# One MLP activation step moved from VectorE to ScalarE, and eight query tiles moved into the attention stage

## The chip, the cores and the metric

The kernel runs on one core of a Trainium2 chip. The metric is the device time of one execution in microseconds. The five engines run their own instruction queues in order and meet through semaphores: TensorE (PE: matmuls, with PEld for its weight loads), VectorE (DVE), ScalarE (ACT), GpSimd (POOL, here mostly the issuer of reshuffling transfers) and SyncE (SP, here the issuer of all weight loads).

## What is computed

A two-layer trunk on 256 tokens of width 2048, float32. Layer 0 is a Mamba-2 mixer and an MLP; layer 1 is differential attention (keys and values made from layer 0's output) and an MLP. What matters here is the MLP and the normalised inputs of the attention projections:

```python
def sq_relu_mlp(h, w_up, w_down):
    return jnp.square(jax.nn.relu(h @ w_up)) @ w_down

# reference(), layer 1:
k, v = shared_kv(h, kv_norm_w, w_kv, k_norm_w)          # rms_norm(h, kv_norm_w) @ w_kv
h = h + diff_attention(rms_norm(h, attn_norm_w[j]), k, v, w_q[j], ...)
h = h + sq_relu_mlp(rms_norm(h, mlp_norm_w[l]), w_up[l], w_down[l])
```

w_up is 2048 x 8192 and w_down 8192 x 2048.

## The kernel before

**Pieces.** All weights stream from memory in pieces of 128 x 1024 (512 KB). SP loads a piece, ScalarE copies it into a rounded first part (`w_hi`), VectorE subtracts to get the remainder (`w_lo`), and TensorE multiplies three times: first part by first part, remainder by first part, first part by the stationary remainder. Rings of four buffers hold the raw piece, the first part and the remainder: the first part of piece n+4 waits until TensorE has used piece n, and the raw load of a piece waits for a remainder four loads earlier. An ordinary piece is 12 matmuls of 512 columns. Where the order of the engines matters it is written out by hand: every engine runs the same loop over pieces, and other steps stand behind a piece's own step at fixed places of the loop.

**The MLP** (function `mlp`, once for each engine, called for both layers) goes through four chunks c of 2048 inner columns, and each chunk through four pairs p of 512-column halves: p = 0 and 1 make the four up halves u = 0 to 3, p = 2 and 3 the four down halves. A pair has 19 pieces: 7 "forms" of 6 matmuls each, alternating with ordinary pieces (a Strassen-like scheme that saves one product in eight), and then six ordinary pieces, 13 to 18. The first pair of chunk 0 is 16 ordinary pieces without forms. VectorE prepares the forms (`t1_t3`, `t2`, `t4`), puts them together (`add_forms`, behind piece 12 or so), and adds a finished half from PSUM to them (`add_half`, L1582) into one of two buffers, `sums[0]` for even and `sums[1]` for odd halves. The first half of a pair is added behind piece 15 of the pair, the second behind piece 2 or 3 of the next pair.

**From an up half to the down product.** `square` (L1680, VectorE) makes max(x, 0) * x of the added half in place; `turn_up` (L1538, VectorE) transposes blocks of 32 into a buffer; POOL (`spread`, L2026 and L2031) sends that out to memory and back in four transfers, which turns the blocks into channel order in `channels` (two buffers, used in turn); ScalarE (`up_hi`) and VectorE (`up_lo`) make the stationary first part and remainder. `spread` takes its calls in order; before the four transfers back of call n it waits until `turned_lo` has counted n-2, since then the channel buffer is free.

**From a residual block to the stationary tiles.** The same path serves the four 512-column blocks of the residual stream: `add_down` updates the block, `turn_resid` transposes it, `spread` reshuffles it, `resid_hi` (L1052, ScalarE) and `resid_lo` (L1551, VectorE) make the tiles, four instructions for each list of norm weights. For the attention stage the list `to_att` has two entries: key and value tiles (region RA) and query tiles (region RC). Before the change, in the last pair (c = 3, p = 3) of layer 0's MLP, the tiles of block 0 are made behind piece 12 and those of block 1 behind piece 15, eight on either engine; block 2 is added and turned behind piece 15, and its tiles are made behind piece 2 of the attention stage; block 3 follows there.

**The attention stage** (function `pair`, first turn) multiplies keys and values first: pieces 0 to 5 are one product over channels 0 to 1535 (tile index kt = 0, 2, ... 10), pieces 6 to 11 the other, pieces 12 and 13 the first of the query product, and so on. TensorE waits for `turned_lo` where a new block of four tiles begins. Its weight parts are L890 (ScalarE) and L1297 (VectorE) there, its matmuls L514 to L516; in the MLP they are L1081 and L1603 for ordinary pieces with matmuls L689 to L691, and L1091 and L1609 for forms with L715 to L717.

Of the kernel before, what the change touches and what calls it, by code (L numbers as in the profile page):

```python
# [20 lines left out]
ACT = mybir.ActivationFunctionType  # L21
# [38 lines left out]
T_OUT, T_MLP0, T_MLP0_END, T_WO, T_MLP1 = 0, 4, 20, 24, 28  # L60
# [159 lines left out]
def trunk(nc, x, mlp_norm_w, w_up, w_down, ssm_norm_w, ssm_w_in, ssm_conv_w, ssm_conv_b, ssm_dt_bias,  # L220
# [3 lines left out]
    with ctx:  # L224
# [264 lines left out]
        def _(pe):  # L489
# [319 lines left out]
            def pair(j, first):  # L809
                pos = Pos(ATT0, j, PER_PAIR)  # L810
                for i in range(PER_PAIR):
                    m, kt = LATE_ORDER[i] if first else (i // 8, 2 * (i % 8))
                    if first:
                        if i == 0:
                            pe.wait_ge(sem("resid_added"), R_WO - 1)
                        if m == 0 and kt == 12:
                            pe.wait_ge(sem("kv_lo"), 1)
                        elif m == 0 and kt % 4 == 0 or m == 2 and kt == 12:
                            pe.wait_ge(sem("turned_lo"), T_MLP0_END + 1 + kt // 4)
                        if m == 2 and kt == 0:  # L820
                            pe.wait_ge(sem("resid_added"), R_WO)
                    else:
                        if i == 0:
                            wait(pe, sem("o_lo"), j - 1)
                        if i == 8:
                            pe.wait_ge(sem("k_read"), j)
                        if i == 16:
                            pe.wait_ge(sem("q_read"), j)
                    ps, region = ((aux[0], RA), (acc[0], RA), (acc[1], RC))[m]
                    piece(pos, i, ps, NB, region + kt, kt == 0, kt == KT - 2)  # L830
                    if not first:
                        if i == 4:
                            turn_q(j - 1)
                        if i == 7:
                            scores_a(j - 1)
                        if i == 9:
                            pe.wait_ge(sem("v_read"), j + 1)
                            scores_b(j - 1)
                        if i == 15:
                            turn_p(j - 1)  # L840
                        if i == 16:
                            apply_p(j - 1)
                        if i == 20:
                            turn_o(j - 1)
# [33 lines left out]
        def _(act_e):  # L878
            a = act_e
# [191 lines left out]
            def mlp(layer, base, load0, R, T, T_carry, before, after):  # L1071
# [27 lines left out]
                def fresh_relu(u):  # L1099
# [3 lines left out]
                    a.wait_ge(sem("h_squared"), squared[0])  # L1103
                    a.activation(sums[u], halves[u][:, :, :], ACT.Relu).then_inc(sem("relu_made"), 1)

                def up_hi(c, u):
                    a.wait_ge(sem("spread"), c * 256 + (T + u + 1) * 64)
                    a.activation(st[:, RB + 4 * u:RB + 4 * u + 4, 0, :].rearrange("p k (b i) -> p k b i", i=32),
                                 channel_tiles[(T + u + 1) % 2], ACT.Copy).then_inc(sem("turned_hi"), 1)
# [7 lines left out]
                for c in range(4):  # L1117
                    for p, (at, units) in enumerate(chunk_pairs(c)):
                        start = base + chunk_start(c) + at
                        made = 15 * layer + formed(c, p)  # L1120
                        fresh = c == 0 and p == 0
                        for j, (what, half, kt) in enumerate(units):
                            if what == "d":
                                direct_hi(start + j)
                            else:
                                form_hi(start + j, what, made)
                            if fresh:
                                if j == 2:
                                    resid_hi(2, T - 1, before)
                                if j == 4:  # L1130
                                    resid_squares(3, R)
                                if j == 10:
                                    resid_hi(3, T, before)
                                if j == 12:
                                    sums_hi(0, 1, sums[1])
                                continue
                            late = c == 0 and p == 1
                            if p == 1:
                                if late and j in (1, 3):
                                    fresh_relu(j // 2)  # L1140
                                if j == (8 if late else 7):
                                    up_hi(c, 0)
                                if j == (10 if late else 9):
                                    sums_hi(4, 2 + c, sums[0])
                                if j == 14:
                                    up_hi(c, 1)
                            if p == 2:
                                if j == 6:
                                    up_hi(c, 2)
                                if j == 14:  # L1150
                                    up_hi(c, 3)
                            if p == 3 and c == 3 and after is not None:
                                if j in (3, 6, 16):
                                    resid_squares({3: 0, 6: 1, 16: 2}[j], R + 12 + {3: 1, 6: 2, 16: 3}[j])
                                if j in (12, 15):
                                    resid_hi(j // 15, T_carry + j // 15 + 1, after)
                            if j == (12 if late else 11 if p == 1 else 9):
                                if p == 3 and c == 3 and after is not None:
                                    a.wait_ge(sem("h_squared"), squared[0])
                                free, n = (("resid_added", R + 4 * c - 1), ("sums_lo", 5 * layer + 2 + c),  # L1160
                                           ("turned", c * 4 + T + 3), ("resid_added", R + 4 * c + 1))[p]
                                first_form(start, made, free, n)
# [55 lines left out]
            def pair(j, first):  # L1218
                pos = Pos(ATT0, j, PER_PAIR)
                for i in range(PER_PAIR):  # L1220
                    hi(pos, i)
                    if first and i == 2:
                        resid_hi(2, T_MLP0_END + 3, to_att)
                    if first and i == 4:
# [65 lines left out]
        def _(v):  # L1290
# [252 lines left out]
                v.wait_ge(sem("resid_added"), added)  # L1543
                turn(h[:, :, n * NB:(n + 1) * NB], turned, turned % 2)

            def resid_lo(n, turned, targets, ready="turned_hi", signal="turned_lo"):
                v.wait_ge(sem(ready), turned if ready == "turned_hi" else 1)
                for region, w in targets:
                    for i in range(4):
                        kt = region + 4 * n + i  # L1550
                        ins = v.scalar_tensor_tensor(squares(st[:, kt, 1, :]), channel_tiles[turned % 2][:, i], param(w + 4 * n + i),  # L1551
                                                     squares(st[:, kt, 0, :].bitcast(F32)), ALU.mult, ALU.subtract)
                ins.then_inc(sem(signal), 1)
# [39 lines left out]
            def mlp(layer, base, load0, R, T, T_carry, before, after, prev, squared):  # L1593
# [97 lines left out]
                for c in range(4):  # L1691
                    for p, (at, units) in enumerate(chunk_pairs(c)):
# [4 lines left out]
                        for j, (what, half, kt) in enumerate(units):  # L1697
# [30 lines left out]
                            if p == 1:  # L1728
# [2 lines left out]
                                    turn_up(c, j // 2)  # L1731
                                if not late and j == 3:
                                    add_half(layer, 1, start - 1)
                                    square(c, 1)
                                if not late and j == 5:
                                    turn_up(c, 1)
                                if j == (8 if late else 7):
# [16 lines left out]
                            if p == 3:  # L1754
                                if j in (1, 3):
                                    add_down(layer, c, j // 2, R, start - 3 + j)
                                if carry and j in (2, 5):
                                    turn_resid(j // 3, R + 13 + j // 3, T_carry + j // 3 + 1)
                                if carry and j in (12, 15):
                                    resid_lo(j // 15, T_carry + j // 15 + 1, after)  # L1760
                            if j == (13 if late else 12 if p == 1 else 10):
                                add_forms(start, made)
                            if j == 15:
                                if p < 2:
                                    add_half(layer, 0, start + 11)
                                    square(c, 2 * p)
                                if p == 3:
                                    add_down(layer, c, 2, R, start + 11)
                                    if carry:
# [61 lines left out]
            def pair(j, first):  # L1831
                pos = Pos(ATT0, j, PER_PAIR)
                for i in range(PER_PAIR):
                    lo(pos, i)
                    if first and i == 2:
                        resid_lo(2, T_MLP0_END + 3, to_att)
                    if first and i == 3:
                        add_down(0, 3, 3, R_MLP0, ATT0 - 1)
                        turn_resid(3, R_WO, T_MLP0_END + 4)
                    if first and i == 14:  # L1840
                        resid_lo(3, T_MLP0_END + 4, to_att[:1], "kv_hi", "kv_lo")
                    if first and i == 18:
                        resid_lo(3, T_MLP0_END + 4, to_att[1:])
                    if first and i == 6:
# [252 lines left out]
```

## Time and profile before

| | us |
|---|---|
| median of 3 runs (2435.06 to 2437.08) | 2435.22 |
| profiled execution | 2436.56 |
| span of the profiled execution, first to last instruction | 2434.8 |
| TensorE matmuls busy | 2409.7 |
| VectorE busy | 1936.6 |
| ScalarE busy | 1285.5 |

The mean granted clock of TensorE is 0.997. A matmul of 512 columns is recorded as 0.39 us long, but the next one starts 0.23 us after it, so that 12 take 2.72 us. In a timeline row the first number is the start from the span's beginning in us, the second the busy time of the row, xN the number of instructions merged in it, and the bracket the engine's idle time ahead of it and who ended that.

### The profile page before, as it was taken

What the parts mean: (1) busy time and instruction counts of PE and PEld (TensorE: products, weight loads), DVE (VectorE), ACT (ScalarE), POOL (GpSimd) and SP (SyncE); (2) the same over time, 40 slices, a digit from 0 to 9 for tenths busy, and PEclk for the clock granted to TensorE, in tenths of its full rate; (3) what the DMA queues carried; (4) which work ended last, traced back from release to release, by engine and by line L of the source; (5) the groups of instructions that cost most, each with busy time, mean ns of one, the idle gap of its engine ahead of it and who ended that gap; (6) DMA issues with size and microseconds to landing.
All of it is one profiled execution on the core that took longest, in us unless ns stands there. A gap on an engine that the chain in (4) does not pass through costs nothing.

```text
span 2434.8 us, 31244 instructions
## 1 busy us (share of the span) xinstructions
PE 2409.7 (99%) x11503; PEld 2005.9 (82%) x11503; DVE 1936.6 (80%) x2107; ACT 1285.5 (53%) x1544; POOL 259.9 (11%) x394
## 2 busy tenths in 40 slices
PE   8999999999999999999999999999999999999999
PEld 7888888888888888888888788888888888888887
DVE  5788888875579788888899666666688898898897
ACT  5555665554455455455545555555555545455453
POOL 1011111111001011000011111101201010010010
PEclk9999999999999999999999999999999999999999
DMA  7777777767778668577677666555887676677684
GB/s 207 225 226 225 230 226 225 231 215 235 222 237 256 209 212 262 182 232 227 210 242 228 201 209 187 181 178 182 254 262 223 209 241 216 224 230 222 196 254 160
DMA packets 288111, 535.35 MB, mean 220 GB/s; under 512 B 22319, under 2 KB 55441, under 8 KB 286977
## 3 DMA queue, kind: packets, MB, share of 16 engines
q1 hardware_dynamic: 264736, 457.87, 59.5%
q0 software_dynamic: 22976, 75.91, 10.8%
q8 instruction: 68, 1.11, 0.2%
q14 instruction: 43, 0.34, 0.0%
q10 hardware_dynamic: 288, 0.11, 0.0%
HBM read 498.09 MB, written 35.72 MB: 219 GB/s over the span
## 4 chain that ended last, share of the span: by engine, by line
PE 63%; issue 26%; DMA 5%; DVE 4%; POOL 2%; ACT 1%; SPq 0%; POOLq 0%; ACTq 0%
PE acc L514 9%; PE acc L516 9%; PE acc L515 9%; PE acc L689 7%; PE acc L691 7%; PE acc L690 7%; DMA spread<-work 4%; POOL work L2031 2%; PE aux L514 2%; PE aux L516 2%; PE aux L515 2%; PE aux L531 1%; PE aux L530 1%; PE aux L529 1%; PE aux L715 1%
## 5 line engine op out<-in xcount | busy, mean ns | idle before, releaser
L1081 ACT ACTIVATE w_hi<-w_raw 128x1024 fp32r<-128x1024 f32 x392 | 414.9, 1060 | 508.1 <-PE acc L691 386.5
L1297 DVE TENSOR_TENSOR w_lo<-w_raw,w_hi 128x1024 fp32r<-128x1024 f32 x353 | 427.9, 1220 | 240.9 <-ACT w_hi L890 240.4
L689 PE MATMUL acc<-w_hi,stationary 128*128 128x512 f32 x1564 | 610.9, 391 | 7.0 <-DVE w_lo L1603 7.0
L690 PE MATMUL acc<-w_lo,stationary 128*128 128x512 f32 x1564 | 609.3, 390 | 0.0
L691 PE MATMUL acc<-w_hi,stationary 128*128 128x512 f32 x1564 | 609.1, 389 | 0.0
L1603 DVE TENSOR_TENSOR w_lo<-w_raw,w_hi 128x1024 fp32r<-128x1024 f32 x392 | 475.6, 1219 | 127.1 <-ACT w_hi L1081 122.2
L890 ACT ACTIVATE w_hi<-w_raw 128x1024 fp32r<-128x1024 f32 x353 | 370.3, 1058 | 312.8 <-PE acc L516 156.8
L514 PE MATMUL acc<-w_hi,stationary 128*128 128x512 f32 x960 | 379.4, 395 | 0.0
L516 PE MATMUL acc<-w_hi,stationary 128*128 128x512 f32 x960 | 374.0, 390 | 0.0
L515 PE MATMUL acc<-w_lo,stationary 128*128 128x512 f32 x960 | 373.8, 389 | 0.0
L689 PEld LDWEIGHTS acc<-w_hi,stationary 128*128 128x128 f32 x1564 | 293.9, 188 | 73.7 <-DVE w_lo L1603 12.9
L691 PEld LDWEIGHTS acc<-w_hi,stationary 128*128 128x128 f32 x1564 | 294.0, 188 | 61.6
L690 PEld LDWEIGHTS acc<-w_lo,stationary 128*128 128x128 f32 x1564 | 294.0, 188 | 60.4
L1091 ACT ACTIVATE w_hi<-work 128x1024 fp32r<-128x1024 f32 x210 | 222.7, 1061 | 123.9 <-PE acc L691 78.2
L1609 DVE TENSOR_TENSOR w_lo<-work,w_hi 128x1024 fp32r<-128x1024 f32 x210 | 255.6, 1217 | 38.1 <-ACT w_hi L1091 37.9
L516 PEld LDWEIGHTS acc<-w_hi,stationary 128*128 128x128 f32 x960 | 180.2, 188 | 38.0
L514 PEld LDWEIGHTS acc<-w_hi,stationary 128*128 128x128 f32 x960 | 180.3, 188 | 36.6
L515 PEld LDWEIGHTS acc<-w_lo,stationary 128*128 128x128 f32 x960 | 180.4, 188 | 36.2
L2026 POOL DMA_DIRECT2D spread<-work x44 | 31.8, 723 | 1148.6 <-DVE work L1538 935.8
L514 PE MATMUL aux<-w_hi,stationary 128*128 128x512 f32 x320 | 125.5, 392 | 3.1 <-DVE w_lo L1297 3.1
L515 PE MATMUL aux<-w_lo,stationary 128*128 128x512 f32 x320 | 125.2, 391 | 0.0
L516 PE MATMUL aux<-w_hi,stationary 128*128 128x512 f32 x320 | 125.2, 391 | 0.0
(244 smaller groups left out, 2873.3 us busy)
## 6 DMA issues: line engine op xcount, KB each, us to landing
w_raw<-in_w_up SPq DMA_DIRECT2D x200, 512.0 KB
w_raw<-in_w_down SPq DMA_DIRECT2D x192, 512.0 KB
w_raw<-in_ssm_w_in SPq DMA_DIRECT2D x129, 512.0 KB
w_raw<-in_ssm_w_out SPq DMA_DIRECT2D x64, 512.0 KB
work<-in_w_down SPq DMA_DIRECT2D x64, 512.0 KB
w_raw<-in_w_kv SPq DMA_DIRECT2D x64, 512.0 KB
work<-in_w_up SPq DMA_DIRECT2D x56, 512.0 KB
spread<-work POOLq DMA_DIRECT2D x44, 512.0 KB, 4.2
```

The costliest lines, as they stand in the source:

```text
L514: pe.matmul(o, xh, hi[:, k], start=start, stop=False)
L515: pe.matmul(o, xh, lo[:, k], start=False, stop=False)
L516: mm = pe.matmul(o, xl, hi[:, k], start=False, stop=stop)
L689: pe.matmul(o, xh, hi[:, k], start=starts[t] and k == 0, stop=False)
L690: pe.matmul(o, xh, lo[:, k], start=False, stop=False)
L691: mm = pe.matmul(o, xl, hi[:, k], start=False, stop=last and k == 1)
L890: a.activation(whi[:, pos.slot(off), :], raw[:, pos.raw_slot(off), :], ACT.Copy).then_inc(sem("hi_made"), 1)
L1081: a.activation(whi[:, unit % RING, :], raw[:, slot, :], ACT.Copy).then_inc(sem("hi_made"), 1)
L1091: a.activation(whi[:, unit % RING, :], quad[:, i, :], ACT.Copy).then_inc(sem("hi_made"), 1)
L1297: v.tensor_tensor(wlo[:, s, :], raw[:, pos.raw_slot(off), :], whi[:, s, :].bitcast(F32), ALU.subtract).then_inc(sem("lo_made"), 1)
L1603: v.tensor_tensor(wlo[:, s, :], raw[:, slot, :], whi[:, s, :].bitcast(F32), ALU.subtract).then_inc(sem("lo_made"), 1)
L1609: v.tensor_tensor(wlo[:, s, :], quad[:, form_buffer[form], :], whi[:, s, :].bitcast(F32), ALU.subtract).then_inc(sem("lo_made"), 1)
```

## The change

Of the four up halves of a chunk, the second (except in chunk 0, where it is made in another way from the first pair) and the third are made non-negative and squared by ScalarE, in two instructions (`relu`, behind pieces 4 and 16 of pair 1), where VectorE did it in one (`square`, behind pieces 3 and 15). The first and fourth stay on VectorE. And in the last pair of layer 0's MLP both engines make only the key and value tiles of blocks 0 and 1, counted by semaphores of their own (`kv_hi`, `kv_lo`); their query tiles are made behind pieces 0 and 1 of the attention stage and counted by `turned_hi` and `turned_lo`. TensorE's waits follow that.

```diff
@@ tensor engine, attention stage, first turn
-                        if m == 0 and kt == 12:
-                            pe.wait_ge(sem("kv_lo"), 1)
-                        elif m == 0 and kt % 4 == 0 or m == 2 and kt == 12:
+                        if m == 0 and kt in (0, 4, 12):
+                            pe.wait_ge(sem("kv_lo"), {0: 1, 4: 2, 12: 3}[kt])
+                        elif (m == 0 or m == 2) and kt % 4 == 0:
                             pe.wait_ge(sem("turned_lo"), T_MLP0_END + 1 + kt // 4)
@@ scalar engine, mlp
+                def relu(c, u):
+
+                    n = 7 * layer + 2 * c + u - 1
+                    a.wait_ge(sem("half_read"), 2 * U + 8 * c + u + 1)
+                    a.activation(sums[u % 2], sums[u % 2], ACT.Relu).then_inc(sem("rectified"), 1)
+                    a.wait_ge(sem("rectified"), n)
+                    a.activation(sums[u % 2], sums[u % 2], ACT.Square).then_inc(sem("up_made"), 1)
+
...
+                                if not late and j == 4:
+                                    relu(c, 1)
                                 if j == 14:
                                     up_hi(c, 1)
+                                if j == 16:
+                                    relu(c, 2)
...
                                 if j in (12, 15):
-                                    resid_hi(j // 15, T_carry + j // 15 + 1, after)
+                                    resid_hi(j // 15, T_carry + j // 15 + 1, after[:1], "kv_hi")
@@ scalar engine, attention stage
                     hi(pos, i)
+                    if first and i < 2:
+                        resid_hi(i, T_MLP0_END + i + 1, to_att[1:])
                     if first and i == 2:
                         resid_hi(2, T_MLP0_END + 3, to_att)
@@ vector engine
-            def resid_lo(n, turned, targets, ready="turned_hi", signal="turned_lo"):
-                v.wait_ge(sem(ready), turned if ready == "turned_hi" else 1)
+            def resid_lo(n, turned, targets, ready=None, signal="turned_lo"):
+                v.wait_ge(sem(ready[0] if ready else "turned_hi"), ready[1] if ready else turned)
@@ vector engine, mlp
                                 if not late and j == 3:
                                     add_half(layer, 1, start - 1)
-                                    square(c, 1)
                                 if not late and j == 5:
                                     turn_up(c, 1)
...
                                 if carry and j in (12, 15):
-                                    resid_lo(j // 15, T_carry + j // 15 + 1, after)
+                                    resid_lo(j // 15, T_carry + j // 15 + 1, after[:1], ("kv_hi", j // 15 + 1), "kv_lo")
...
                                 if p < 2:
                                     add_half(layer, 0, start + 11)
-                                    square(c, 2 * p)
+                                    if p == 0:
+                                        square(c, 0)
@@ vector engine, attention stage
                     lo(pos, i)
+                    if first and i < 2:
+                        resid_lo(i, T_MLP0_END + i + 1, to_att[1:])
                     if first and i == 2:
                         resid_lo(2, T_MLP0_END + 3, to_att)
...
-                        resid_lo(3, T_MLP0_END + 4, to_att[:1], "kv_hi", "kv_lo")
+                        resid_lo(3, T_MLP0_END + 4, to_att[:1], ("kv_hi", 3), "kv_lo")
```

In `mlp`, `late` is true in pair 1 of chunk 0 alone, `carry` in the last pair of layer 0.

## Rows read from the trace of the kernel before

**Rows 1.** The page, engines: busy us, share of the span, instructions.

```profile
PE 2409.7 (99%) x11503; PEld 2005.9 (82%) x11503; DVE 1936.6 (80%) x2107; ACT 1285.5 (53%) x1544; POOL 259.9 (11%) x394
```

**Rows 2.** Waits of TensorE, whole span: total us, times, longest us.

```profile
PE acc L689 <- DVE w_lo L1603: 7.0, 8, 2.2
...
PE aux L514 <- DVE w_lo L1297: 3.1, 2, 2.7
```

**Rows 3.** Timeline of TensorE, layer 0, chunk 1, pair 1, pieces 12 and 13.

```profile
918.65 0.39 PE L717 MATMUL acc<-w_hi,stationary 128*128 128x512 f32 x1
919.75 0.50 PE L689 MATMUL acc<-w_hi,stationary 128*128 128x512 f32 x1 [0.71 <-DVE w_lo L1603]
```

**Rows 4.** Timeline of VectorE, same pair, pieces 3 to 13.

```profile
896.38 1.22 DVE L1582 TENSOR_TENSOR work<-acc,work 128x1024 f32<-128x1024 f32 x1
897.63 1.22 DVE L1680 SCALAR_TENSOR_TENSOR work<-work 128x1024 f32<-128x1024 f32 x1
898.78 1.22 DVE L1609 TENSOR_TENSOR w_lo<-work,w_hi 128x1024 fp32r<-128x1024 f32 x1
899.91 1.22 DVE L1603 TENSOR_TENSOR w_lo<-w_raw,w_hi 128x1024 fp32r<-128x1024 f32 x1
...
914.56 1.23 DVE L1609 TENSOR_TENSOR w_lo<-work,w_hi 128x1024 fp32r<-128x1024 f32 x1 [0.54 <-ACT w_hi L1091]
...
918.47 2.36 DVE L1603 TENSOR_TENSOR w_lo<-w_raw,w_hi 128x1024 fp32r<-128x1024 f32 x2
```

**Rows 5.** Timeline of ScalarE, same pair, pieces 4 and 5.

```profile
894.37 1.06 ACT L1091 ACTIVATE w_hi<-work 128x1024 fp32r<-128x1024 f32 x1 [0.30 <-PE aux L717]
897.09 1.06 ACT L1081 ACTIVATE w_hi<-w_raw 128x1024 fp32r<-128x1024 f32 x1 [1.66 <-PE acc L691]
```

**Rows 6.** Groups by line, ScalarE, whole span: count | busy us, mean ns | idle before.

```profile
L1108 ACT ACTIVATE stationary<-work 128x1024 fp32r<-128x1024 f32 x32 | 33.5, 1046 | 1.1 <-DMA work<-spread 1.1
...
L1104 ACT ACTIVATE work<-acc 128x1024 f32<-128x1024 f32 x4 | 4.0, 1006 | 0.0
...
L900 ACT ACT_TABLE_LOAD x1 | 1.3, 1283 | 3.5 <-issue 3.5
```

**Rows 7.** Timeline of VectorE, chunk 1, pair 2: fourth half added, piece 4's remainder.

```profile
936.45 1.22 DVE L1582 TENSOR_TENSOR work<-acc,work 128x1024 f32<-128x1024 f32 x1 [0.34 <-PE acc L691]
...
942.28 1.18 DVE L1609 TENSOR_TENSOR w_lo<-work,w_hi 128x1024 fp32r<-128x1024 f32 x1
```

**Rows 8.** Timeline of TensorE, same pair: the first matmul of piece 4.

```profile
944.40 0.39 PE L715 MATMUL aux<-w_hi,stationary 128*128 128x512 f32 x1
```

**Rows 9.** Timeline of VectorE, last pair of layer 0's MLP into the attention stage.

```profile
1348.07 3.25 DVE L1551 SCALAR_TENSOR_TENSOR stationary<-work,params,stationary 128x256 fp32r<-128x256 f32 x8
...
1353.94 1.25 DVE L1538 STREAM_TRANSPOSE work<-resid 128x1024 f32<-128x1024 f32 x1
1355.12 3.50 DVE L1603 TENSOR_TENSOR w_lo<-w_raw,w_hi 128x1024 fp32r<-128x1024 f32 x3
...
1372.81 3.26 DVE L1551 SCALAR_TENSOR_TENSOR stationary<-work,params,stationary 128x256 fp32r<-128x256 f32 x8 [6.70 <-ACT stationary L1052]
1375.99 1.22 DVE L1297 TENSOR_TENSOR w_lo<-w_raw,w_hi 128x1024 fp32r<-128x1024 f32 x1
...
1380.99 3.51 DVE L1297 TENSOR_TENSOR w_lo<-w_raw,w_hi 128x1024 fp32r<-128x1024 f32 x3
```

**Rows 10.** Timeline of ScalarE, attention stage: first parts of block 2's tiles.

```profile
1369.47 3.31 ACT L1052 ACTIVATE stationary<-work,params 128x256 fp32r<-128x256 f32 x8 [4.61 <-DMA work<-spread]
```

**Rows 11.** Timeline of POOL: block 2's transfers, out and back.

```profile
1355.48 0.72 POOL L2026 DMA_DIRECT2D spread<-work  x1 [19.08 <-DVE work L1538]
1359.56 2.33 POOL L2031 DMA_DIRECT2D work<-spread  x4 [3.35 <-DMA spread<-work]
```

**Rows 12.** Transfers by line: count, KB each, median us from issue to landing.

```profile
work<-spread POOLq DMA_DIRECT2D x176, 128.0 KB, 4.8
```

**Rows 13.** Busy time by stretch: us, PE, PEld, DVE, ACT, POOL, clock, DMA, GB/s.

```profile
1377.50:1381.50 4.00, 4.00 (x12) 2.92 (x11) 3.93 (x5) 1.68 (x5) 0.14 (x1) 0.59 0.41 133
```

## The prediction

> **What bounds the kernel now.** I read the engine totals first: TensorE's matmuls cover 99% of the span [rows 1], so only its waits can be won, and any new wait is paid in full. Next the waits of TensorE alone, sorted by what it waited for: one kind is behind VectorE's weight remainders in the two MLPs, eight times, 7.0 us, the longest 2.2; another behind the same step in the attention stage, twice, 3.1 us, the longest 2.7 [rows 2]. Then the timelines of TensorE, VectorE and ScalarE around these places. Six of the eight are one pattern: the second column pair (the pair that takes over an up half from the pair before) of chunks 1 to 3 in either layer, piece 13. The next matmul there starts 1.10 us after the one before it, where 0.23 is the usual step [rows 3], and right behind the end of that piece's remainder, 918.47 + 1.23 = 919.70 [rows 4]. VectorE works without a break from piece 3's remainder up to piece 13's; its only gap is 0.54 us at piece 12, and that is ScalarE waiting on VectorE in turn [rows 4]. So in these pairs VectorE's queue, in order, sets TensorE's time. The remaining long waits lie where layer 0's MLP goes over into the attention stage: there the remainder of piece 16 of the last pair comes late, and later piece 3 of the attention stage [rows 2, 9].
>
> **Part 1: the second up half (chunks 1 to 3, both layers, six times).** Removed from VectorE: one relu-times-self instruction, 1.22 us long, 1.15 from its start to the next one's [rows 4]. Added to ScalarE, between the first weight parts of pieces 4 and 5: Relu and Square of 128x1024 float32. The nearest rows are the copies of sums (1.05 us, same shape and memory) and the Relu of the first chunk (1.01 us, same shape, from PSUM) [rows 6]; I take 1.05 for each. The Square waits for the Relu; an instruction that waits for the one before it on its own engine starts 0.03 us after that one's end in VectorE's row of the square itself (896.38 + 1.22 = 897.60, then 897.63), instead of overlapping it by 0.09 (898.78 + 1.22, next at 899.91) [rows 4]. I take both figures for ScalarE.
>
> What is queued behind: ScalarE takes the half over only when VectorE has added it, at 897.60 [rows 4]; its own next step, piece 5's first part, ran at 897.09 [rows 5] and so was out of the way before. Now it stands behind: Relu 897.63 to 898.68, Square 898.71 to 899.76, piece 5's first part 899.67 to 900.73, and VectorE's remainder of piece 5 can start at 900.76. Before it started at 899.91 [rows 4]. VectorE does piece 4 right after the addition (its first part is there since 894.37 + 1.06 [rows 5]) and then idles for some 1.9 us. The 1.15 us saved is thus spent waiting, and the queue is 0.85 us later than before. The transposition behind piece 5 isn't held further: the Square is done at 899.76. From there to piece 13 nothing in VectorE's queue is slack, so piece 13's remainder, and TensorE with it, is 0.85 us later: 6 x 0.85 = **+5.1 us**. Bounds: 1.0 us each and no hand-off gives 0.7 a time, 4.2 in all; a hand-off of 0.2 on ScalarE gives 1.0, 6.1 in all.
>
> A table load is the other price that ScalarE could ask. In the trace it made one in the whole run, 1.28 us, though it runs Copy, Relu, Square, Tanh and Exp [rows 6], so I price it at nothing. The Trainium skill, "ScalarE: Activation LUTs", section "What ACT_TABLE_LOAD costs", has every change to a function of another set cost a load and a drain, about 2.66 us; by that with two changes a time the sum would be an estimated 32 us higher. The trace's single load speaks against it here.
>
> **Part 2: the third up half (every chunk, eight times).** Same handing over at piece 16: ScalarE holds piece 17's first part until Square is done, VectorE finishes piece 16 and waits for 17, and its queue leaves the pair about 0.85 us later. Nobody pays: in the next pair VectorE waits for TensorE itself before it adds the fourth half (0.34 us idle [rows 7]), so 0.5 is left at most, and the tightest piece behind it has its remainder at 942.28 + 1.18 = 943.46, for a matmul that starts at 944.40 [rows 7, 8], 0.94 us of cover. If that cover were gone, each of the eight would cost what exceeds it. The spread of the third half starts 0.85 us later too; its tiles are for later pieces of that pair. **0 us**, bounds 0 to +1.
>
> **Part 3: query tiles of blocks 0 and 1.** At pieces 12 and 15 of the last pair each engine makes four tiles instead of eight. Eight take VectorE 3.25 us and ScalarE 3.31 [rows 9, 10], so four save 1.63 and the two places 3.2 in VectorE's queue. The transposition of block 2 moves from 1353.94 to about 1350.75, and piece 16's remainder from 1356.3 (the first of the three at 1355.12) to 1353.1 [rows 9], about when TensorE comes to it. So the 2.2 us wait goes [rows 2].
>
> What is late next is the same thing as before, block 2's tiles. Their path: transposition, transfer out, transfer back (the queue of POOL), first parts on ScalarE, remainders on VectorE, and behind these in VectorE's order the remainder of attention piece 3, for which TensorE waited 2.7 us [rows 2, 9, 10]. Two things move on it. The transfer back may only be issued when block 0's buffer is free. That was long so; now the buffer is freed by block 0's query tiles, behind attention piece 0. I follow it: pieces 17 and 18 and attention piece 0 on VectorE from 1353.1 in steps of 1.15 give 1356.55; ScalarE's four tiles end then too; VectorE's four end at 1358.2; POOL issues at 1358.5, against 1359.56 before [rows 11]: 1.05 us earlier, not 3.2. The transfer itself took 9.9 us, 1359.56 to ScalarE's start at 1369.47 [rows 10, 11], beside four weight loads issued right before it; those loads go out 3.2 us earlier now, the transfer back only 1.05, so about 2 us more of their traffic is done by then, of which I credit 1.6. The median piece of such a transfer lands 4.8 us after its issue, and the fourth piece is issued 1.74 us after the first [rows 11, 12], so an undisturbed one takes 6.5. Behind the landing nothing changes: 3.3 us, 3.26 us, then piece 3 [rows 9, 10]. Piece 3's remainder ends 1.05 + 1.6 = **2.65 us earlier**, at 1374.6 instead of 1377.2, and piece 4 follows it by the same VectorE work as before (its remainder began at 1380.99 [rows 9]). TensorE's changed waits (key tiles at pieces 0 and 2, query tiles from piece 12 on) are met long before: block 1's query tiles end about 1362.6, when TensorE is in piece 0. None of this issues a transfer of its own, and SP's loads wait only for remainders. Bounds: 4.5 us earlier with 6.5 us of transfer, and nothing at all with 11.
>
> TensorE then waits about 4.9 us at piece 3 instead of 2.7, since it starts piece 16 at about 1353.2 and six pieces of 12 matmuls at 0.227 bring it there at 1369.6: most of what the last pair won is given back there. After the old wait the granted clock fell to 0.59 in a 4 us stretch [rows 13], mostly its lower level (1.2 GHz), which was covered because piece 4's remainder came late anyway. After a longer wait it may stay low a little longer: 0 to +1 us, taken as 0.
>
> **Sum.** 5.1 + 0 - 2.65 = +2.45 us. The profiled execution took 2436.56 us with a span of 2434.8, so 2439.0; the median of the runs, 2435.22, lies 1.34 below that execution, so **2437.7 us**. That is +0.10%; about 0.2%, 4.9 us, is what can be told from no change here.
>
> **Rivals.**
> The work goes to ScalarE for free and VectorE keeps its 1.15 us: piece 13's wait (1.10 - 0.23 = 0.87 us, and a slow first matmul of 0.1) vanishes six times, 5.8 us, with part 3 8.5 us: 2426.8. It asks that piece 5's first part ends with piece 4's remainder at 900.0 - 1.15 = 898.85, 1.2 us after the addition, where Relu, Square and the part take 3.1. Against it stands ScalarE's order.
> Slower: the transfer back of block 2 is late. If it lands no earlier than 1369.47, that is, takes 11 us or more from its new issue, because it shares with the next loads, part 3 gives nothing, and with up to 1 us of lower clock the sum is +5.1 to +6.1: 2440.3 to 2441.3. For it: it took 9.9 us already, nearly the most. Against it: its loads are earlier.
> Table loads: each of the six Relu and Square pairs loads twice at the row's 1.28 us: 6 x 2.56 = 15 us more, 2453. Against it: one load in the run.
> The change does not do what it says, since the moved tiles still stand on the path through the freed buffer: that is inside the forecast as its 1.05.
>
> **How the numbers follow.** Forecast 0.68: all of it within 0.2%, +0 to +4.8. Late transfer 0.22 and table loads 0.02, both over 0.2% slower: 0.24. Free 0.08. The bounds (4.2 to 6.1, 0 to 1, -4.5 to 0, 0 to 1) add up to -0.3 to +8; a little under the lower end for the spread of the runs, and without the last of the late transfer: 2433.5 to 2442.5.
>
> **What would show it.** Part 1: VectorE idle for about 1.9 us before piece 5's remainder, released by ScalarE, and TensorE's wait at piece 13 about 0.85 longer, six times; wrong if that wait is gone. Part 2: no new wait of TensorE in the third pairs. Part 3: no wait at piece 16 of the last pair, the transfer back issued at about 1361 (1358.5 and three shifts of 0.85), one longer wait at attention piece 3. The forecast falls if ScalarE reaches piece 5 before the addition, or if that transfer takes under 6 or over 11 us.

## The result, and the profile after

| | before | after |
|---|---|---|
| median, 20 runs each (us) | 2435.55 (2434.39 to 2438.79) | 2439.02 (2437.23 to 2442.55) |
| profiled execution (us) | 2436.56 | 2440.83 |
| its span (us) | 2434.8 | 2439.1 |
| VectorE busy (us) | 1936.6 | 1919.1 |
| ScalarE busy (us) | 1285.5 | 1311.2 |

The ratio is 1.0014, with a 95% interval of 1.0007 to 1.0020: slower by 3.5 us (1.7 to 4.9), less than 0.2%. The forecast was 2.45 us slower. VectorE lost 17.5 us of busy time and ScalarE took on 25.7; the time of the kernel went the other way.

The engine totals of after, on the page, and the waits of TensorE (total us, times, longest us) answer rows 1 and 2. Line numbers have moved: L1617 is L1603 of before, L1311 is L1297, L1623 is L1609, L1596 is L1582, L1565 is L1551, L1552 is L1538, L2042 and L2047 are L2026 and L2031; L1110 and L1112 are the new Relu and Square.

```profile
PE 2410.1 (99%) x11503; PEld 2004.9 (82%) x11503; DVE 1919.1 (79%) x2093; ACT 1311.2 (54%) x1572; POOL 260.0 (11%) x394
...
PE acc L689 <- DVE w_lo L1617: 7.8, 12, 0.7
PE aux L514 <- DVE w_lo L1311: 5.5, 2, 4.9
```

The eight waits in the MLPs have become twelve shorter ones, and their longest, 2.2 us at piece 16 of layer 0's last pair, is gone. The two in the attention stage went from 3.1 to 5.5 us.

The timeline of VectorE in chunk 1, pair 1 of layer 0, pieces 4 to 13, answers rows 4:

```profile
898.30 1.21 DVE L1596 TENSOR_TENSOR work<-acc,work 128x1024 f32<-128x1024 f32 x1
899.44 1.21 DVE L1623 TENSOR_TENSOR w_lo<-work,w_hi 128x1024 fp32r<-128x1024 f32 x1
902.68 1.23 DVE L1617 TENSOR_TENSOR w_lo<-w_raw,w_hi 128x1024 fp32r<-128x1024 f32 x1 [2.03 <-ACT w_hi L1081]
...
921.24 2.36 DVE L1617 TENSOR_TENSOR w_lo<-w_raw,w_hi 128x1024 fp32r<-128x1024 f32 x2
```

The square is gone, and in its place stand 2.03 us of idle time, ended by ScalarE's first part of piece 5. The timeline of ScalarE at that place answers rows 5:

```profile
896.29 1.06 ACT L1091 ACTIVATE w_hi<-work 128x1024 fp32r<-128x1024 f32 x1 [0.30 <-PE aux L717]
899.55 1.06 ACT L1110 ACTIVATE work<-work 128x1024 f32<-128x1024 f32 x1 [2.20 <-DVE work L1596]
900.64 1.06 ACT L1112 ACTIVATE work<-work 128x1024 f32<-128x1024 f32 x1
901.61 1.04 ACT L1081 ACTIVATE w_hi<-w_raw 128x1024 fp32r<-128x1024 f32 x1
```

Before, piece 5's first part ran 1.66 us after TensorE had let it go [rows 5]; now ScalarE first waits 2.20 us for VectorE's addition, and the part follows Square. TensorE in the same pair, pieces 9 and 13 (rows 3):

```profile
913.37 0.50 PE L689 MATMUL acc<-w_hi,stationary 128*128 128x512 f32 x1 [0.60 <-DVE w_lo L1617]
...
922.52 0.50 PE L689 MATMUL acc<-w_hi,stationary 128*128 128x512 f32 x1 [0.69 <-DVE w_lo L1617]
```

Before, piece 9 started 0.38 us after the matmul ahead of it, with 0.23 the usual step:

```profile
910.21 0.39 PE L717 MATMUL acc<-w_hi,stationary 128*128 128x512 f32 x1
910.59 0.50 PE L689 MATMUL acc<-w_hi,stationary 128*128 128x512 f32 x1
```

From the addition's start to piece 13's first matmul it was 919.75 - 896.38 = 23.37 us [rows 3, 4] and is 922.52 - 898.30 = 24.22: 0.85 us more, as forecast. The other five pairs agree. When the matmuls of the two traces are matched one by one, in order (11503 in each), TensorE falls 0.81 to 0.85 us behind in each of the six, 4.96 us together, and not at all in the pairs right behind them.

At the end of layer 0's MLP, the timelines of VectorE, POOL, ScalarE and TensorE (rows 9 to 11; the row of the forms' addition in the last pair, L1634 before and L1648 after, serves as a common mark). First VectorE of before, for the mark:

```profile
1336.09 0.68 DVE L1634 TENSOR_TENSOR work<-aux,work 128x512 f32<-128x512 f32 x1
```

Then after:

```profile
1340.45 0.68 DVE L1648 TENSOR_TENSOR work<-aux,work 128x512 f32<-128x512 f32 x1
...
1355.17 1.25 DVE L1552 STREAM_TRANSPOSE work<-resid 128x1024 f32<-128x1024 f32 x1
1356.34 3.51 DVE L1617 TENSOR_TENSOR w_lo<-w_raw,w_hi 128x1024 fp32r<-128x1024 f32 x3
...
1374.71 3.26 DVE L1565 SCALAR_TENSOR_TENSOR stationary<-work,params,stationary 128x256 fp32r<-128x256 f32 x8 [6.95 <-ACT stationary L1052]
1377.88 1.22 DVE L1311 TENSOR_TENSOR w_lo<-w_raw,w_hi 128x1024 fp32r<-128x1024 f32 x1
...
1356.71 0.72 POOL L2042 DMA_DIRECT2D spread<-work  x1 [16.16 <-DVE work L1552]
1363.21 2.33 POOL L2047 DMA_DIRECT2D work<-spread  x4 [5.78 <-DVE stationary L1565]
...
1371.37 3.31 ACT L1052 ACTIVATE stationary<-work,params 128x256 fp32r<-128x256 f32 x8 [5.50 <-DMA work<-spread]
...
1379.16 0.79 PE L514 MATMUL aux<-w_hi,stationary 128*128 128x512 f32 x1 [4.94 <-DVE w_lo L1311]
```

From the mark, block 2 is transposed after 14.72 us (17.85 before), the transfer back is issued after 22.76 (23.47), its last part has landed by 30.92 (33.38; the start of the ScalarE row that waited for it), and piece 3's remainder begins after 37.43 (39.90). The transfer back is now released by VectorE's tiles (L1565), no longer by the landing of the transfer out [rows 11].

### The profile page after: what moved, and what is told of

Same layout as the page of the kernel before. It is cut to its first block, busy times and chain, and to the rows that moved or that the text cites. A ratio compares the mean times of both kernels' runs of the same rounds, so it can differ in the third digit from the quotient of the medians.

```text
span 2439.1 us, 31260 instructions
## 1 busy us (share of the span) xinstructions
PE 2410.1 (99%) x11503; PEld 2004.9 (82%) x11503; DVE 1919.1 (79%) x2093; ACT 1311.2 (54%) x1572; POOL 260.0 (11%) x394
## 4 chain that ended last, share of the span: by engine, by line
PE 60%; issue 26%; DMA 6%; DVE 4%; POOL 2%; ACT 1%; DVEq 0%; SPq 0%; ACTq 0%; POOLq 0%
PE acc L514 8%; PE acc L516 8%; PE acc L515 8%; PE acc L689 7%; PE acc L690 7%; PE acc L691 7%; DMA spread<-work 4%; PE aux L514 2%; PE aux L515 2%; PE aux L516 2%; POOL work L2047 2%; PE aux L529 1%; PE aux L530 1%; PE aux L531 1%; PE aux L715 1%
## 5 line engine op out<-in xcount | busy, mean ns | idle before, releaser
L1311 DVE TENSOR_TENSOR w_lo<-w_raw,w_hi 128x1024 fp32r<-128x1024 f32 x353 | 427.8, 1220 | 236.5 <-ACT w_hi L890 236.1
L1617 DVE TENSOR_TENSOR w_lo<-w_raw,w_hi 128x1024 fp32r<-128x1024 f32 x392 | 476.2, 1220 | 155.0 <-ACT w_hi L1081 149.9
L1623 DVE TENSOR_TENSOR w_lo<-work,w_hi 128x1024 fp32r<-128x1024 f32 x210 | 255.6, 1217 | 35.7 <-ACT w_hi L1091 35.5
L2042 POOL DMA_DIRECT2D spread<-work x44 | 31.8, 723 | 1147.0 <-DVE work L1552 933.8
```

Of the source, the lines that this page charges most:

```text
L1311: v.tensor_tensor(wlo[:, s, :], raw[:, pos.raw_slot(off), :], whi[:, s, :].bitcast(F32), ALU.subtract).then_inc(sem("lo_made"), 1)
L1617: v.tensor_tensor(wlo[:, s, :], raw[:, slot, :], whi[:, s, :].bitcast(F32), ALU.subtract).then_inc(sem("lo_made"), 1)
L1623: v.tensor_tensor(wlo[:, s, :], quad[:, form_buffer[form], :], whi[:, s, :].bitcast(F32), ALU.subtract).then_inc(sem("lo_made"), 1)
```

## The experiments

All were timed beside runs of the kernel before on the same chip: 2435.12 us median in the first set, 2435.00 in the second. "Changed kernel" is the one after the change. It was not timed again in these sets: a difference to it is taken to its median of the first measurement, 2439.02, where the kernel before took 2435.55, so such differences are uncertain by about half a microsecond. In the cuts, "..." stands for lines left out, and the comments behind "#" are added for the reader.

### Each part alone

**Part 1**, the second half only (an edit of the kernel before):

```diff
+                                if not late and j == 4:
+                                    relu(c, 1)            # n = 3 * layer + c
...
                                     add_half(layer, 1, start - 1)
-                                    square(c, 1)
```

> Only the second half's relu and square go to ScalarE (chunks 1 to 3, both layers); the rest as before the change. Theory: ScalarE's piece 5 is held until Square is done, VectorE idles about 2 us and is 0.85 us later from there to piece 13: +5.1 us on before, with 0.85 us more of TensorE's waiting in each of the six pairs. Rival 1 (the work leaves VectorE for nothing): 5.8 us faster than before, the waits at pieces 9 and 13 gone. Rival 2 (the whole loss of the change comes from the tiles moved into the attention stage): within 1 us of before.

Measured: 2439.48 us, ratio 1.0019 (1.0010 to 1.0028), +4.4 us. This is the whole loss of the change and more. Both rivals fall: it isn't free, and the loss doesn't come from the attention stage. The waits of TensorE between 880 and 940 us (chunk 1, pair 1) are 1.3 us in two pieces; before, the same window of time held one of 0.7.

**Part 2**, the third half only (again of the kernel before):

```diff
+                                if j == 16:
+                                    relu(c, 2)            # n = 4 * layer + c + 1
...
                                     add_half(layer, 0, start + 11)
-                                    square(c, 2 * p)
+                                    if p == 0:
+                                        square(c, 0)
```

> Only the third half's relu and square go to ScalarE (all chunks, both layers). Theory: VectorE is 0.85 us later at the pair's end, and what TensorE has in hand in the next pair covers it: within 1 us of before, no wait of TensorE in the third pairs. Rival (the cover does not hold): eight times what exceeds it, up to +6.8 us with eight new waits.

Measured: 2435.07 us, ratio 0.9999 (0.9990 to 1.0008). Nothing, as forecast. The waits of TensorE, whole span:

```profile
PE acc L689 <- DVE w_lo L1613: 7.1, 8, 2.2
```

These are the same eight as before [rows 2]; none is new.

**Part 3**, the query tiles only (the changed kernel with `relu` taken out and `square` put back):

> Only the query tiles of blocks 0 and 1 move into the attention stage. Theory: 2.6 us faster than before: the wait at piece 16 of the last pair goes, the one at attention piece 3 grows to about 5 us, and block 2's transfer back is issued some 1 us earlier than before and lands some 2.6 us earlier. Rival (it costs, because the freed buffer holds the transfer): 0 to +2 us. Rival (nothing is given back): 5 to 6 us faster.

Measured: 2433.05 us, ratio 0.9990 (0.9981 to 0.9999), -2.1 us. The interval just shuts out the rival that it costs, and its lower end, -4.6, the one that nothing is given back. The three parts alone add up to +4.4 - 0.1 - 2.1 = +2.2 us.

### How much cover the third half has

The changed kernel, with the third half's Relu done a second time before Square:

```diff
+                    m = 2 if u == 2 else 1
-                    a.activation(sums[u % 2], sums[u % 2], ACT.Relu).then_inc(sem("rectified"), 1)
+                    for i in range(m):
+                        a.activation(sums[u % 2], sums[u % 2], ACT.Relu).then_inc(sem("rectified"), 1)
```

> The changed kernel with the third half's Relu run twice (the second leaves the values as they are): VectorE leaves each of the eight second pairs 1.09 us later than in the changed kernel. It measures the cover behind the third half. Theory, by the changed kernel's trace (tightest piece has 0.87 us in chunks 1 to 3, 0.48 in chunk 0): new waits of about 0.3 us six times and 0.7 us twice, +3.3 us on the changed kernel. Rival (cover much larger than these pieces show): 0. Rival (no cover left): 8 x 1.09 = +8.7 us.

Measured: 2443.11 us, ratio to before 1.0033 (1.0021 to 1.0045), 4.1 us over the changed kernel's 2439.02 (3.3 was expected). The new waits stand where the trace had the tightest piece, piece 4 of pair 2; TensorE in chunk 0 and in chunk 1, layer 0:

```profile
773.77 0.50 PE L715 MATMUL aux<-w_hi,stationary 128*128 128x512 f32 x1 [0.38 <-DVE w_lo L1625]
...
944.52 0.39 PE L691 MATMUL acc<-w_hi,stationary 128*128 128x512 f32 x1
944.98 0.50 PE L715 MATMUL aux<-w_hi,stationary 128*128 128x512 f32 x1
```

In chunk 1 the step is 0.46 us where 0.23 is usual, and the next is slower by 0.1: 0.33 a time, close to the 0.3 expected. Matched matmul by matmul with the kernel before, these pairs cost 0.37 to 0.42 us six times and 0.8 twice (0.3 and 0.7 expected), 4.0 us together. So the third half's move costs nothing because 0.9 us of cover (0.5 in chunk 0) lies behind it, and 1.09 us more is already too much.

### ScalarE's order, or ScalarE's work?

The changed kernel with the same instructions in another order (the third half keeps Relu and Square together at piece 16; VectorE's transposition goes one piece later, since it needs the Square):

```diff
-                                if not late and j == 4:
-                                    relu(c, 1)
+                                if not late and j == 5:
+                                    relu(c, 1)            # Relu alone
+                                if not late and j == 6:
+                                    squared_relu(c, 1)    # waits for rectified, then Square
...
-                                if not late and j == 5:
+                                if not late and j == 6:
                                     turn_up(c, 1)
```

> The changed kernel, but the second half's Relu stands behind piece 5's first part and its Square behind piece 6's on ScalarE, and VectorE transposes the half behind piece 6 instead of 5: same instructions, another order. Theory (ScalarE's order is the cause, not the move): VectorE keeps some 0.9 us of the 1.15 it saves, the waits at pieces 8 and 9 go and the one at 13 shrinks from 0.87 to about 0.2 us: some 10 us faster than the changed kernel, 8 faster than before. Rival (Relu and Square on ScalarE cost by their length wherever they stand): the changed kernel's time.

Measured: 2427.57 us, ratio to before 0.9971 (0.9960 to 0.9983): 7.4 us faster than before and 11.5 faster than the changed kernel. ScalarE and VectorE at the same pair (pieces 5 and 6, 3 to 13):

```profile
895.39 1.06 ACT L1081 ACTIVATE w_hi<-w_raw 128x1024 fp32r<-128x1024 f32 x1 [1.66 <-PE acc L691]
896.36 1.04 ACT L1109 ACTIVATE work<-work 128x1024 f32<-128x1024 f32 x1
897.30 1.04 ACT L1091 ACTIVATE w_hi<-work 128x1024 fp32r<-128x1024 f32 x1
898.25 1.04 ACT L1114 ACTIVATE work<-work 128x1024 f32<-128x1024 f32 x1
...
894.68 1.22 DVE L1601 TENSOR_TENSOR work<-acc,work 128x1024 f32<-128x1024 f32 x1
895.81 1.22 DVE L1628 TENSOR_TENSOR w_lo<-work,w_hi 128x1024 fp32r<-128x1024 f32 x1
896.95 1.22 DVE L1622 TENSOR_TENSOR w_lo<-w_raw,w_hi 128x1024 fp32r<-128x1024 f32 x1
898.38 1.22 DVE L1628 TENSOR_TENSOR w_lo<-work,w_hi 128x1024 fp32r<-128x1024 f32 x1 [0.21 <-ACT w_hi L1091]
...
915.82 2.36 DVE L1622 TENSOR_TENSOR w_lo<-w_raw,w_hi 128x1024 fp32r<-128x1024 f32 x2
```

Relu stands behind piece 5's first part, when the addition is done (895.90), and waits for nothing; piece 6's first part stands between Relu and Square, so that no instruction of ScalarE waits for the one right ahead of it. VectorE's idle time falls from 2.03 to 0.21 us, and from the addition to piece 13's remainder it takes 21.14 us, against 22.94 in the changed kernel and 22.09 before [rows 4]. ScalarE does the same work. So the loss was its order. By matched matmuls TensorE gains 0.95 to 0.99 us on the kernel before in each of the six pairs, 5.8 us together, where the changed kernel loses 4.96; the rest of the 7.4 us comes from part 3, which this version has too.

### The freed buffer, or the traffic?

The changed kernel, with block 0's query tiles back behind piece 12 of the last pair:

```diff
                                     resid_hi(j // 15, T_carry + j // 15 + 1, after[:1], "kv_hi")
+                                if j == 12:
+                                    resid_hi(0, T_carry + 1, after[1:])
...
-                    if first and i < 2:
+                    if first and i == 1:
                         resid_hi(i, T_MLP0_END + i + 1, to_att[1:])
```

and likewise on VectorE.

> The changed kernel, but block 0's query tiles are made behind piece 12 of the last pair as before; only block 1's go into the attention stage. The buffer that block 2's transfer back needs is then free early. Theory (the freed buffer holds the transfer): VectorE turns block 2 1.6 us later, yet the transfer back is issued right behind the landing of the transfer out, 1.5 to 2 us earlier than in the changed kernel; attention piece 3 is 0 to 1.5 us earlier, since the transfer then shares more with the weight loads. Rival (the buffer does not matter, the turn of block 2 sets it): 1.6 us slower than the changed kernel.

Measured: 2438.72 us, ratio to before 1.0015 (1.0005 to 1.0024), the changed kernel's time. POOL and ScalarE:

```profile
1355.50 0.72 POOL L2046 DMA_DIRECT2D spread<-work  x1 [17.20 <-DVE work L1554]
1359.58 2.33 POOL L2051 DMA_DIRECT2D work<-spread  x4 [3.36 <-DMA spread<-work]
...
1369.39 3.31 ACT L1052 ACTIVATE stationary<-work,params 128x256 fp32r<-128x256 f32 x8 [4.86 <-DMA work<-spread]
```

The buffer did hold the transfer: now it is issued 4.08 us after the transfer out (6.50 in the changed kernel), released by that one's landing. But it takes 1369.39 - 1359.58 = 9.81 us instead of 8.16. From transfer out to landing it is 13.9 us against 14.7, and block 2 is transposed 1.2 us later; the two nearly cancel. Counted from the forms' addition in the last pair, piece 3's remainder began 0.4 us later than in the changed kernel, where 0 to 1.5 us earlier was expected. Neither theory names what set the time: issued earlier, the transfer takes longer, as it did before the change (9.9 us [rows 10, 11]).

### Tiles or order at attention piece 3?

The changed kernel, with block 2's tiles behind attention piece 4, so behind the last block's addition and transposition:

```diff
-                    if first and i == 2:
+                    if first and i == 4:
                         resid_hi(2, T_MLP0_END + 3, to_att)
```

and likewise on VectorE.

> The changed kernel, but block 2's tiles stand behind attention piece 4 on both engines instead of piece 2, and the last block's addition and transposition, still behind piece 3, so come ahead of them. Theory (TensorE waits at attention piece 3 for VectorE's order, not for the tiles, which it needs at piece 4): no wait at piece 3, a wait of 1 to 2 us at piece 4 that ends with the tiles; piece 4 starts some 6 us earlier: 6 us faster than the changed kernel, 2.5 faster than before. Rival (the landing of the transfer sets it in any order): within 1 us of the changed kernel.

Measured: 2432.28 us, ratio to before 0.9990 (0.9981 to 0.9999), 6.7 us under the changed kernel. TensorE's only wait between 1340 and 1400 us, and VectorE around it:

```profile
PE aux L514 <- DVE stationary L1565: 1.4, 1, 1.4
...
1363.57 2.35 DVE L1311 TENSOR_TENSOR w_lo<-w_raw,w_hi 128x1024 fp32r<-128x1024 f32 x2
1365.84 1.22 DVE L1596 TENSOR_TENSOR work<-acc,work 128x1024 f32<-128x1024 f32 x1
1367.09 1.41 DVE L1604 SCALAR_TENSOR_TENSOR resid<-work,small,resid 128x512 f32<-128x512 f32 x2
1368.54 1.25 DVE L1552 STREAM_TRANSPOSE work<-resid 128x1024 f32<-128x1024 f32 x1
1369.71 1.18 DVE L1311 TENSOR_TENSOR w_lo<-w_raw,w_hi 128x1024 fp32r<-128x1024 f32 x1
1371.93 3.25 DVE L1565 SCALAR_TENSOR_TENSOR stationary<-work,params,stationary 128x256 fp32r<-128x256 f32 x8 [1.03 <-ACT stationary L1052]
```

VectorE fills what was 6.95 us of waiting for the transfer with the remainders of pieces 3 and 4 and the last block's addition. TensorE waits 1.4 us, at piece 4, for the tiles themselves. The transfer took 1368.59 - 1360.14 = 8.45 us, against 8.16 in the changed kernel:

```profile
1360.14 2.33 POOL L2047 DMA_DIRECT2D work<-spread  x4 [5.78 <-DVE stationary L1565]
...
1368.59 3.31 ACT L1052 ACTIVATE stationary<-work,params 128x256 fp32r<-128x256 f32 x8 [1.74 <-DMA work<-spread]
```

So it was no shorter; most of the old wait was the order of VectorE's queue.

**Both orders together:**

> The orders of both: Relu behind piece 5 and Square behind 6, and block 2's tiles behind attention piece 4. Theory: the two add up, some 16 us faster than the changed kernel, about 14 us (0.6%) faster than before, since they lie in different stages. Rival (one wait hides another): less than 10 us faster than the changed kernel.

Measured: 2420.93 us, ratio to before 0.9945 (0.9931 to 0.9958): 14.1 us faster than before, 18.1 faster than the changed kernel. They add up (11.5 + 6.7 = 18.2). TensorE's one long wait in the attention stage is 1.1 us here. This version beats both kernels.

## Why the prediction was right, point by point

**Part 1.** Forecast +0.85 us six times, +5.1; the pair shown gives 0.85, all six in that trace 4.96, the part alone +4.4 (2.4 to 6.8). Relu and Square took 1.06 us each (1.05 was taken) and Square started 0.03 us after Relu's end (899.55 + 1.06, then 900.64), the hand-off read from VectorE's row. The groups by line of after:

```profile
L1110 ACT ACTIVATE work<-work 128x1024 f32<-128x1024 f32 x14 | 14.9, 1063 | 44.5 <-DVE work L1596 44.5
L1112 ACT ACTIVATE work<-work 128x1024 f32<-128x1024 f32 x14 | 14.8, 1061 | 0.4
...
L900 ACT ACT_TABLE_LOAD x1 | 1.3, 1283 | 3.5 <-issue 3.5
```

The 44.5 us that ScalarE idles ahead of the Relus is all for VectorE's addition, 3.2 us a time. One point of detail was wrong: the wait was forecast to grow at piece 13, and it grew at piece 9 (0.60 us on TensorE's row), with a first small one at piece 8 (its first matmul came 0.34 us after the one ahead of it); piece 13's own stayed 0.69 (0.71 before [rows 3]). A queue that is late all along shows first at the piece with the least in hand; the sum up to piece 13 is the same.

The table load stayed at one, with 28 new instructions, so it was rightly priced at nothing: what the Trainium skill, "ScalarE: Activation LUTs", section "What ACT_TABLE_LOAD costs", charges for a change of set did not arise. The free rival fell on ScalarE's order, by the split. The same skill, "TensorE: Matmul & The Clock Gate", section "Architectural detail: the array is 16× 32×32, not 1× 128×128", states that ScalarE and VectorE take their queues strictly in order; the rows shown here agree, the 2.03 us of VectorE's idle time being such an instruction held at the head.

**Part 2.** Forecast 0, measured -0.1 us alone, and the doubled Relu showed the cover near the size read from rows 7 and 8.

**Part 3.** Forecast -2.65 us, with the transfer back issued 1.05 earlier and shorter by 1.6. By the mark: issued 0.71 earlier, landed 2.46 earlier, piece 3's remainder 2.47 earlier. On the clock of its own trace it was issued at 1363.21, where about 1361 was forecast; 1.92 us of that was there before chunk 1, as told below. The transfer took 8.16 us (8.3 was taken). Alone it gave -2.1 us. TensorE waited 4.94 us at piece 3 (4.9 forecast). The reason given for the shorter transfer, less of the weight loads' traffic beside it, is consistent with the version whose transfer was issued early and took 9.81, but no run changed the loads alone, so it is argued and not shown.

**The sum.** +2.45 forecast; the parts measured alone give +2.2, the two kernels' medians +3.5 (1.7 to 4.9). In the two profiled executions, matched matmul by matmul, TensorE loses 4.96 us in the six pairs (5.1 forecast), nothing behind the third halves (0 forecast), and gains 2.46 from layer 0's last pair into the attention stage (2.65 forecast): +2.5 together. The last of these is less sure than it looks: the two versions that leave that stage as before, parts 1 and 2 alone, pass it 0.7 and 0.6 us faster than the profile of before does.

The spans of the two executions differ by 4.3 us. Of that, 1.92 had built up by 400 us, ahead of the first moved instruction (TensorE's first matmul of chunk 1, pair 1, starts at 892.75 before and 894.67 after), among it a wait of 1.4 us in the first mixer that before did not have:

```profile
PE acc L596 <- DVE work L1476: 1.4, 1, 1.4
```

The profiles of the doubled Relu and of the version with the tiles behind piece 4 have this wait at 0.3 and 0.5 us, the others not at all, so it isn't the change's. The last microsecond between forecast and medians lies within the interval and isn't assigned to any step.

## What to carry to other kernels

An engine with half its time idle isn't free where its queue is the one that feeds the bound: before a step is moved to it, read what stands right behind the new place in its order, and when that was due. Put the step where its input is already there, and let what the other engines need next go ahead of it: with that order the whole change won 7.4 us instead of losing 3.5, part 3's 2 us included in both. Behind which pieces Relu and Square stand was changed in one go, so how much of it comes from keeping the two apart isn't shown. And a wait that ends with an engine's row isn't yet a wait for that row: attention piece 3 waited 4.94 us for tiles that only piece 4 needed.

## What the runs showed that was not expected

Of block 2's transfer back: issued 2.4 us sooner behind its transfer out, it took 1.65 us longer (9.81 against 8.16), so that freeing its buffer 2.4 us sooner brought the landing only 0.8 us nearer.

TensorE's clock: in the kernel before the granted clock fell twice here, behind the wait of 2.7 us at attention piece 3 [rows 13], and behind the wait of 2.2 us at piece 16 of the last pair (columns as in rows 13):

```profile
1357.00:1361.00 4.00, 4.00 (x13) 3.08 (x12) 2.75 (x3) 1.12 (x2) 1.44 (x3) 0.59 0.99 304
```

In the changed kernel the wait at piece 16 is gone and this stretch with it: the clock is 1.00 from 1350 to 1374 us. The forecast didn't name this: its 0.227 us a matmul, up to piece 3, is the step at full clock. It changes nothing in the sum, since TensorE then reaches piece 3 sooner and waits there longer. Behind that longer wait the clock fell again. The busy time by stretch of the changed kernel (wait 4.94 us), of part 3 alone (wait 5.4), and of the doubled Relu (wait 4.6):

```profile
1379.50:1383.50 4.00, 4.00 (x12) 2.88 (x11) 3.93 (x5) 1.78 (x5) 0.24 (x1) 0.66 0.47 133
```

```profile
1373.00:1379.50 6.50, 6.19 (x15) 4.81 (x16) 6.43 (x8) 3.62 (x7) 0.72 (x1) 0.52 0.38 129
```

```profile
1377.50:1384.00 6.50, 6.38 (x18) 4.95 (x19) 6.43 (x8) 3.82 (x7) 0.72 (x1) 0.61 0.39 138
```

In the first the lower level (1.2 GHz) held for about 2.7 of the 4 us, in the second for nearly all of 6.5 us, and in the third, behind the shortest of the three waits, for about 5. So in these runs a longer wait did not mean a longer stretch at the lower level, and what the stretch cost was not measured. With the wait cut to 1.4 and 1.1 us, in the two versions with the new order of tiles, the clock did not fall there: the mean over the whole run is 1.000.
